# A hybrid gMLP / state-space layer: the order of norm and transposes in stage 1, and of the sum-of-squares matmuls in the GLU stage

## What was changed

Stage 1: the load and norm of tile t+1 are recorded ahead of the transposes and evacuations of tile t. GLU stage: the squares have four buffers in place of two, two of them in XT[1], and the fp32 sum of a block is recorded after the matmuls of the third block after it; three sums are left for the end.

```diff
-        def norm_and_transpose(src_ap, src_keys, t, sc_ap, sh_ap, v, bank_base, mkeys=()):
+        def norm_and_transpose(src_ap, src_keys, t, sc_ap, sh_ap, v, bank_base, mkeys=(), stage=0):
             mkeys = list(mkeys)
+            if stage in (0, 1):
+                _norm_part(src_ap, src_keys, t)
+            if stage in (0, 2):
+                _tr_part(src_ap, src_keys, t, sc_ap, sh_ap, v, bank_base, mkeys)
+
+        def _norm_part(src_ap, src_keys, t):
             for c4 in range(4):
...
                  reads=list(src_keys) + [("sm", col + 4)], writes=src_keys)
+
+        def _tr_part(src_ap, src_keys, t, sc_ap, sh_ap, v, bank_base, mkeys):
             for kg in range(4):
...
+            def ph1(t, stage):
+                if stage == 1:
+                    load_x_tile(u, t, t % 2, xsrc)
+                norm_and_transpose(XT[t % 2][:, :], [("xt", t % 2)], t, SCM, MODT[:, 0:16, :], v, (t % 2) * 4, modk(0),
+                                   stage=stage)
+            ph1(0, 1)
             for t in range(8):
-                load_x_tile(u, t, t % 2, xsrc)
-                norm_and_transpose(XT[t % 2][:, :], [("xt", t % 2)], t, SCM, MODT[:, 0:16, :], v, (t % 2) * 4, modk(0))
+                if t < 7:
+                    ph1(t + 1, 1)
+                ph1(t, 2)
             P.barrier()
...
-            SQT = [XT[0][:, 1024:1536], XT[0][:, 1536:2048]]
+            SQT = [XT[0][:, 1024:1536], XT[0][:, 1536:2048], XT[1][:, 1024:1536], XT[1][:, 1536:2048]]
+            pend = []
+
+            def flush_pend(keep):
+                while len(pend) > keep:
+                    ti_, th_, o_ = pend.pop(0)
+                    P.op("pe", lambda e, ti_=ti_, th_=th_, o_=o_: e.matmul(
+                        PS[6 + th_][:, :], lhsT=ONESF[:, :], rhs=SQT[ti_], start=(o_ == 0), stop=(o_ == 7)),
+                        reads=[("sqt", ti_), ("onesf",)], writes=kps(6 + th_))
...
                         ti = tcount % 2
+                        qi = tcount % 4
                         tcount += 1
...
-                        P.op("pool", lambda e, ysl=ysl, ti=ti: e.tensor_tensor(out=SQT[ti], in0=ysl, in1=ysl, op=ALU.mult),
-                             reads=[("yg", o)], writes=[("sqt", ti)])
-                        P.op("pe", lambda e, ti=ti, th=th, o=o: e.matmul(
-                            PS[6 + th][:, :], lhsT=ONESF[:, :], rhs=SQT[ti], start=(o == 0), stop=(o == 7)),
-                            reads=[("sqt", ti), ("onesf",)], writes=kps(6 + th))
+                        P.op("pool", lambda e, ysl=ysl, qi=qi: e.tensor_tensor(out=SQT[qi], in0=ysl, in1=ysl, op=ALU.mult),
+                             reads=[("yg", o)], writes=[("sqt", qi)])
+                        flush_pend(2)
+                        pend.append((qi, th, o))
+            flush_pend(0)
```

## The program it belongs to

```python
h = rmsnorm(x, p["g_pre_mix"]) * (1.0 + scale_m) + shift_m      # stage 1
proj = h @ p["w_in"]
...
y = jax.nn.gelu(y)                                              # end of the S5 mixer
y = y * jax.nn.sigmoid(y @ w_glu + b_glu)                       # GLU stage
...
mix = jnp.concatenate([rmsnorm(y_a, p["g_out_a"]), rmsnorm(y_b, p["g_out_b"])], axis=-1) @ p["w_out"]
```

## The kernel as it stood

| what | value |
|---|---|
| time before, median of 2 runs | 5548.81 us (5443.72 to 5653.91) |
| the profiled execution, its own time | 5363.86 us |
| its span, slowest core | 5362.3 us |
| TensorE matmul busy | 3094.3 us (58%) |
| VectorE busy | 2631.1 us (49%) |
| ScalarE busy | 982.8 us (18%) |
| GpSimd busy | 434.6 us (8%) |
| mean granted TensorE clock over the cores | 0.793 to 0.806 |
| XT<-xs loads, issue to landing | 8.0 us |

### One profiled run, no edit

How to read it: one execution, slowest core, us unless ns; L and a number is a source line. 1 busy time by engine, 2 the same in 40 slices (tenths; PEclk the granted TensorE clock), 3 DMA queues, 4 the chain that set the end, 5 groups by cost and what they waited for, 6 DMA issues and landing times.

```text
span 5362.3 us, 58713 instructions; the slowest of 8 cores (5354.4 to 5362.3 us)
## 1 busy us (share of the span) xinstructions
PE 3094.3 (58%) x19168; PEld 1609.3 (30%) x19168; DVE 2631.1 (49%) x5655; ACT 982.8 (18%) x1501; POOL 434.6 (8%) x558
## 2 busy tenths in 40 slices
PE   0111119333436712999999616724358259999992
PEld 0111014132312301444444213324223134444440
DVE  5666441479962354244443621359912523444435
ACT  1222232212221132200000022213211231000010
POOL 0111000010001000111101110000010001111013
PEclk9999659555567855999999857856578569999996
DMA  5333214175632322454555433212124234444433
GB/s 81 81 84 86 56 37 71 15 136 106 121 57 47 47 73 69 63 79 72 76 74 79 102 118 67 32 38 77 55 34 79 79 78 79 79 71 76 75 63 125
DMA packets 225789, 393.69 MB, mean 73 GB/s; under 512 B 29128, under 2 KB 190864, under 8 KB 208592
## 3 DMA queue, kind: packets, MB, share of 16 engines
q0 software_dynamic: 177920, 230.69, 29.2%
q1 hardware_dynamic: 47568, 159.24, 8.8%
HBM read 564.57 MB, written 56.03 MB: 116 GB/s over the span
## 4 chain that ended last, share of the span: by engine, by line
PE 49%; DVE 23%; issue 12%; ACT 8%; DMA 3%; POOL 2%; DVEq 1%; SPq 1%; ACTq 0%; POOLq 0%
PE PS L1423 17%; PE PS L1440 16%; PE PS L921 4%; PE PS L1307 4%; DVE XT L1161 3%; DVE HT L1161 3%; DVE BIG L472 2%; PE PS L943 2%; PE PS L1270 2%; POOL XT L1474 1%; ACT HT L884 1%; ACT HT L1391 1%; DMA XT<-ys 1%; DVE HT L1396 1%; PE PS L1284 1%
## 5 line engine op out<-in xcount | busy, mean ns | idle before, releaser
L1423 PE MATMUL PS<-HT,WB 128*128 128x512 bf16 x4096 | 891.9, 380 | 0.0
L1440 PE MATMUL PS<-WB,VHR 128*128 128x512 bf16 x4096 | 889.3, 379 | 0.0
L1449 DVE TENSOR_TENSOR BIG<-PS,BIG 128x512 f32<-128x512 f32 x960 | 660.1, 691 | 150.6 <-PE PS L1440 149.6
L1423 PEld LDWEIGHTS PS<-HT,WB 128*128 128x128 bf16 x4096 | 401.8, 98 | 484.6 <-issue 3.3
L1440 PEld LDWEIGHTS PS<-WB,VHR 128*128 128x128 bf16 x4096 | 400.6, 98 | 483.5
L1431 DVE TENSOR_TENSOR VHR<-XT 128x512 bf16<-128x512 f32 x128 | 88.6, 692 | 873.8 <-ACT XT L1429 873.8
L1429 ACT ACTIVATE XT<-PS 128x512 f32<-128x512 f32 x256 | 152.8, 597 | 1557.1 <-PE PS L1423 1557.1
L1161 DVE SCALAR_TENSOR_TENSOR XT<-XT,BIG 128x128 f32<-128x128 f32 (+1 forms) x1152 | 377.4, 388 | 27.6 <-ACT XT L1115 27.6
L1161 DVE SCALAR_TENSOR_TENSOR HT<-HT,BIG 128x128 f32<-128x128 f32 (+1 forms) x1152 | 377.0, 388 | 0.0
L877 PE MATMUL PS<-IDF,XT 128*128 128x128 f32 x256 | 57.4, 417 | 442.0 <-ACT XT L871 442.0
L1384 PE MATMUL PS<-IDF,BIG 128*128 128x128 f32 x256 | 62.5, 422 | 370.2 <-DVE HT L1396 292.7
(11 more groups left out here) (249 smaller groups left out, 3363.4 us busy)
## 6 DMA issues: line engine op xcount, KB each, us to landing
WB<-w_ff POOLq DMA_DIRECT2D x64, 2048.0 KB, 17.4
WB<-w_ada POOLq DMA_DIRECT2D x24, 2048.0 KB, 23.3
BIG<-swb SPq DMA_DIRECT2D x16, 1632.0 KB, 8.1
WB<-w_in POOLq DMA_DIRECT2D x12, 2048.0 KB, 17.1
XT<-xs SPq DMA_DIRECT2D x16, 1024.0 KB, 8.0
BIG<-swb SPq DMA_DIRECT2D x16, 1024.0 KB, 5.8
WB<-w_out POOLq DMA_DIRECT2D x8, 2048.0 KB, 17.2
ys<-XT SPq DMA_DIRECT2D x16, 1024.0 KB, 5.8
```

Source lines behind the costliest of these rows:

```text
L1423: P.op("pe", lambda e, k=k, b=b, wv1=wv1, cc=cc, th=th: e.matmul(PS[b][:, :], lhsT=wv1[:, k, cc * 128:(cc + 1) * 128], rhs=HT[:, k, th * 5 ...
L1440: P.op("pe", lambda e, t=t, nh=nh, b=b, cc=cc, wv2=wv2, ab=ab: e.matmul(PS[b][:, :], lhsT=AT[:, ab, cc, t * 128:(t + 1) * 128], rhs=wv2[:, ...
L1449: P.op("dve", lambda e, b=b, fsl=fsl: e.tensor_tensor(out=fsl, in0=PS[b][:, :], in1=fsl, op=ALU.add), reads=kps(b) + [("f", t, nh)], write ...
```

## On the chip

New time over old: 0.9681, so faster.

The changed kernel takes 5255.57 us, the median of 12 runs (5182.72 to 5520.5), against 5475.11 us, the median of 10 runs of the kernel before. The ratio is 0.9681, with a 95% interval of 0.9625 to 0.9737, and is taken from undisturbed runs alone, while the two medians also hold runs in which one die ran slow. The forecast was 5300 us, in a range of 5190 to 5440, and 2.7% less; the measured time lies in the range, and the ratio says 3.2% less.

A forecast was written before the change was run, and what follows sets the result against it. The prediction took TensorE's serial wait on sigmoid, product and square to bound the GLU stage. Savings of 125 us there and 21 in stage 1, 146 in all, off 5444 us gave about 5300 us, range 5190 to 5440.

The forecast's parts named there:

- The wait itself: GLU stage: deferring the sums removes TensorE's 2.8 us idle in each of 32 blocks, saving 90 us.
- The clock: GLU stage: back-to-back matmuls take 0.22 us each against 0.28, so more than the 90 us should be saved.
- The term that was sized too small: GLU stage: 32 x 4.2 = 135 us saved, taken as 125.
- the ramp of the clock and the sums left for the end: GLU stage: allowance for some ramp and a tail of three sums, with 125 us taken in place of 135.
- the old block's length: GLU stage before the change: 7.1 us from one sigmoid's start to the end of the next block's matmuls.
- the new block: GLU stage after the change: 1.8 us of matmuls and about 1.1 of sum, 2.9 us a block.
- only the filling of a tile's first bank goes: Stage 1: only the wait from copy's end to first evacuation goes, 1.3 us a tile, 21 us for 16 tiles.
- The strongest way to slower: Stage 1 loads lie open (+128 us), GLU stage at half clock (only -51): about 5520 us; slower overall 0.04.
- The level: Whole kernel: start from 5444 us, the lower of two runs before, giving about 5300 us.
- The sum: Whole kernel: 125 us from the GLU stage plus 21 from stage 1, 146 us or 2.7% saved.

## Review

### Why the prediction was right, and where its sum was short

**The main cause.** The GLU stage, 16 blocks of eight matmuls in each of the two units, was a ring on TensorE: matmuls of a block, sigmoid on ScalarE, product on VectorE, square on GpSimd, sum of the squares on TensorE, next block. Deferring the sum by three blocks opened it, and the two GLU stages together fell from 241.7 to 90.3 us, by 151.4. With that part alone the kernel stood 152.5 us under the kernel before, of 178.9 for the whole change. A block went from 7.59 us (unit 0, mean of the 14 from the second block's first matmul at 1584.19 to the last block's at 1690.47; 7.56 in unit 1) to 2.59.

**The gain has two parts, and the forecast named both.** The wait itself: TensorE idled 96.0 us for the squares, and the forecast said 90. The clock: the granted clock in the stage, as a share of TensorE's full speed, rose from 0.71 to 0.94, a mean over stretches at its two levels, 1.2 and 2.4 GHz, as TensorE no longer stood idle for 3 us in each block. Of the 151.4 us, about 94 are idle time of TensorE (96.0 before, 2.1 after) and about 57 are busy time (145.7 before, 88.2 after). That the busy part is the clock's was shown by leaving the ring as it was and giving TensorE twelve useless matmuls to do during the wait: the clock rose to 0.98 and the two stages fell by 54.9 us although the wait stayed. The Trainium skill's page "TensorE: Matmul & The Clock Gate", in "Part 1: The HAM clock gate", says that the throttled state is the default and that activity releases it; the trace agrees: with the idle time filled, eight matmuls take 1.74 us in every block after a unit's first, where in the kernel before they took up to 3.43. That 96.0 and 54.9 add up so nearly to 151.4 is in part chance. With the wait filled a sum still took 1.10 us where after the change it takes 0.86, 8 us over 32 blocks; and after the change the stage begins at the lower clock, where the first 32 matmuls of the two units take 9.76 and 9.09 us in place of 6.92, 5 us in all.

**The term that was sized too small.** The forecast worked out 135 us for the GLU stage and took 125, with 10 off for the ramp of the clock and the sums left for the end; 151.4 came. It read the old block's length from one block, 7.1 us, where the mean is 7.59: under the changing clock the same eight matmuls take 2.24 us in one block and 3.43 in another, and the block read was a quick one. That is 32 x 0.49 = 16 us. And it put the new block at 2.9 us, with 1.1 for a sum. A sum that TensorE has waited for does take 1.10 at the higher clock; one that starts right behind other matmuls takes 0.86, and a block 2.59. That is 32 x 0.31 = 10 us. The two make up the 26 us. The 10 us taken off were about right: 32 x (7.59 - 2.59) = 160 us, 9 more than came.

**Stage 1.** The forecast said that copy and evacuations stay in series on ScalarE and only the filling of a tile's first bank goes, 1.3 us a tile or 21 us. The mechanism was right and the size short. From one tile's statistics to the next it took 15.78 us before (3161.76 to 3177.54) and 14.32 after (3085.35 to 3099.67), 1.46 a tile, since the evacuation now starts as the copy ends, with no wait for TensorE between them (1.33 us before). The two stages fell by 28.8 us. What the sum left out is the ends: the first tile's copy runs under the second tile's statistics, and the last tile's evacuations follow directly on those of the tile before, so a unit shows one copy (2.0 us) and one fill less. Seven tiles at 1.46, a copy and a fill make 13.5 of the 14.4 us a unit.

**The fear that did not come true.** The strongest way to slower was that the tile loads would come to lie open in stage 1 while the GLU stage ran at half clock. Neither came: a tile's statistics wait for a load only at the first tile of unit 1, as before (VectorE idles 53.7 us there, 57.1 before), and the GLU stage ran at 0.94.

**The level, and some luck.** The sum was 146 us, 2.7%; 178.9 us, 3.3% of the span, came. The forecast time was set off from the lower of two runs known then (5444 us), which was 80 us over the profiled execution (5363.9). From that execution the same sum gives 5218 us; the profiled execution of the changed kernel took 5184.9, 5 us under the low end of the range. So the direction, the mechanism and the rough size of the gain were earned; that the median of 5255.6 lies well inside the range was not, for it stands 71 us over the profiled execution, as the start of the forecast stood 80 over its own.

### What to carry to other kernels

Where TensorE sits in a ring with three other engines, put other blocks' matmuls between a block and the small matmul that closes it: one block of lag, tried alone, gave 139 of the 151 us here. Count the gain twice, once for the idle time and once for the busy time that shrinks as the granted clock rises (about 94 and 57 us here), and take the block's length as a mean over many blocks. An order changed ahead of in-order engines gives only what it takes out of the series: in stage 1 that was a bank's fill, 1.46 us a tile, and a copy and a fill at the ends of a unit, since copy and evacuations share ScalarE.

### What had not been expected of the hardware

Work added made the kernel faster: 384 matmuls that compute nothing of use, twelve in each block's wait in the GLU stages of the kernel before, took 53.4 us off the span (ratio 0.9897, 0.9877 to 0.9916), by holding the granted clock at 0.98 where it had been 0.71 and 0.73. In the kernel before, TensorE idled only 3.0 us in each block of 7.6 us, and the granted clock of the stage was 0.71 to 0.73 all the same.
